# Norms ahead of a projection: early pieces of one weight unit by tiles 0+1, 2 and 3, and the second unit's cast moved behind the last tile

## The chip, the core and the metric

The kernel runs on one core of a Trainium2 chip. The metric is the device time of one execution in microseconds. Work is spread over TensorE (matmuls and transposes), VectorE, ScalarE, GpSimd and the queues that issue DMAs (SyncE's for the weights, ScalarE's for small tables). All operands are fp32; the large matmuls read operands that are split into a high part rounded to fp32r and a low part, the rest.

## What is computed

A sequence of 512 tokens of width 1024 goes through two layers of a mixer (gated recurrence, latent attention, memory attention, each with its gate), and then one block of feed-forward, neighbourhood attention with pooling, feed-forward again and a gated side input. Cut to what matters here, the norms and the projections that follow them:

```python
for l in range(DEPTH):                       # DEPTH = 2
    h = x @ w_in[l]
    ...
    y = y @ w_out[l]
    x = _layernorm(DEEPNORM_ALPHA * x + y, ln_g[l], ln_b[l])
...
f = swiglu(rms_norm(h, ffn1_pre_g[i]), ffn1_w_gate[i], ffn1_w_up[i], ffn1_w_down[i])
h = h + 0.5 * rms_norm(f, ffn1_post_g[i])
m = hybrid_mixer(rms_norm(h, mix_pre_g[i]), w_in[i], ...)
h = h + rms_norm(m, mix_post_g[i])
f = swiglu(rms_norm(h, ffn2_pre_g[i]), ffn2_w_gate[i], ffn2_w_up[i], ffn2_w_down[i])
h = h + 0.5 * rms_norm(f, ffn2_post_g[i])
e = (p[i] @ ple_w_proj[i]) * jax.nn.sigmoid(rms_norm(h, ple_pre_g[i]) @ ple_w_gate[i])
h = h + rms_norm(e, ple_post_g[i])
```

## The kernel before

**Tiling.** The 512 tokens are four tiles of 128 (T = 4), the width of 1024 is eight k-tiles of 128. `xs` holds the residual stream by tokens. `xh` and `xl` hold the high and the low part of the normed operand with the width on the partitions, so each tile of tokens is transposed before a projection can read it.

**Blocks, units, pieces.** A projection is a list of `Block`s with up to 512 output columns. Its weights come in units of four k-tiles, `raw` to `wh` and `wl`. A piece is one unit times one of four output banks `j`: per k-tile three matmuls (L880 high by high, L881 and L882 high by low both ways). In a block of kind "tr" the weights are the stationary operand and the tokens move, 512 columns at a time; in kind "nat" a tile of tokens is stationary and 512 weight columns move.

**The way of a unit.** SyncE's queue loads it into `raw[u % 2]` (L810) once the low parts of the unit before the last are made. ScalarE casts it to `wh[u % 3]`, four casts (L1224, in `prepare`), and GpSimd subtracts, four times, to give `wl` (L829). TensorE waits at each k-tile of the first bank for the low part (L862).

**The norms.** There are five norms with a turn of the operand. Norms 1 and 2 are layer norms at the end of the two mixer layers (norm 2 has an rms norm of the next part added, `pre`), norms 3, 4 and 5 are "post" norms (behind the first feed-forward, the mixer and the second feed-forward), each followed by an rms norm with the next part's gain. The next block is "tr" behind norms 1 to 4, and "nat" (the `ple_gate` block) behind norm 5. Behind norm 3 the operand is written in another order of tokens (`by_columns`).

Each engine follows a list of steps that `norm_order` (L221) writes out by hand. Per tile t: VectorE adds up the last matmuls (evac), applies the gain (L1946 or L1950), ScalarE takes the squares and the root (root, L1479 or L1489), VectorE scales and adds to the stream (x, L1958 or L1961), ScalarE takes squares and root of the second norm (root2, L1496), VectorE scales by it in two halves (n, L1969), TensorE transposes each half (t, L1126, "the turn"), ScalarE copies it to `xh` (high, L1504 or L1507), VectorE subtracts to give `xl` (low, L1979 or L1985). Each engine takes its list strictly in order. `turn(t)` waits for n(t) (without a second norm for x(t)) and, from tile 2 on, for low(t - 2), as the transposes use the same banks.

TensorE's list mixes the turns with the last block's pieces ("part") and with pieces of the next block ("early"), in three lots: one before turn(2), one between turn(2) and turn(3), one behind turn(3). Before the change, the early pieces are those over the first half of the tokens (tiles 0 and 1), of both of the next block's units: 8 pieces with 256 moving columns in a "tr" block, 4 whole pieces (j = 0 and 1 of both units) in a "nat" block. In a post norm the lots are a quarter, a half and a quarter of them, in a layer norm a half, a quarter and a quarter. All the pieces over the second half of the tokens follow, when the operand is complete.

ScalarE's list has two entries ("units", n), at which the n-th of the next block's units is cast: unit 0 early in the list, unit 1 ahead of root(3), the last tile's:

```python
act = [root(0), root2(0), [("units", 0)], root(1), high(0), root2(1), root(2), high(1), root2(2),
       [("units", 1)], root(3), root2(3), high(2), high(3)]            # layer norms, L270
...
act.append([("units", 1), ("root", t)] if t == last else [("root", t)])   # post norms, L282
```

## Time and profile before

| | |
|---|---|
| median of 3 runs | 2132.84 us (2132.53 to 2134.81) |
| the profiled execution, own time | 2135.72 us |
| its span | 2133.9 us, 33452 instructions |
| granted TensorE clock | 0.998 |
| weights and tables read | 192.41 MB, 91 GB/s over the span |

The busy times are those of one profiled execution. A matmul's end is modelled and overlaps the next one's start, so what a matmul costs in a stream is the distance of two starts, not its duration. A weight load (PEld) is shown on a row of its own; each matmul has one ahead of it. In the timelines, rows of the same instruction that follow each other are merged ("x4"), with the time from the first start to the last end.

### The profile page before, as it was taken

How to read it: one execution, taken by the hardware profiler on the slowest of the kernel's cores; microseconds unless marked ns; L12 is line 12 of the kernel's file. 1: busy time of each engine (PE TensorE's matmuls, PEld its weight loads, DVE VectorE, ACT ScalarE, POOL GpSimd, SP SyncE). 2: the span in 40 equal slices, each digit the busy share in tenths (PEclk: the TensorE clock that was granted, in tenths of full speed). 3: DMA queues.
4: the chain of work that ended last, by engine and by line, in shares of the span. 5: the costliest groups of instructions: out<-in, count | busy, mean ns of one | idle time of the engine just before them, and what ended most of it. 6: DMA issues, size and time to landing. Idle time of an engine off the chain costs nothing.

```text
span 2133.9 us, 33452 instructions
## 1 busy us (share of the span) xinstructions
PE 2097.6 (98%) x13804; PEld 1738.6 (81%) x13804; DVE 897.0 (42%) x1639; ACT 789.2 (37%) x1607; POOL 884.5 (41%) x688
## 2 busy tenths in 40 slices
PE   8999999999999999999999999999999999999998
PEld 7878887778978888778888888888888888888876
DVE  6074465525265465535432211443422622222264
ACT  4423325554423235555422222344423432222244
POOL 4543433232443433232454444343444345444433
PEclk9999999999999999999999999999999999999999
DMA  6422223122221222122242322232232133332222
GB/s 242 165 78 80 77 67 99 40 80 79 80 81 60 96 67 92 47 77 72 70 148 79 114 94 90 89 131 83 63 115 99 60 103 105 108 113 88 96 69 89
DMA packets 98679, 196.65 MB, mean 92 GB/s; under 512 B 3680, under 2 KB 12256, under 8 KB 98144
## 3 DMA queue, kind: packets, MB, share of 16 engines
q1 hardware_dynamic: 95072, 183.25, 26.3%
q10 hardware_dynamic: 3456, 11.27, 1.5%
q8 instruction: 109, 1.79, 0.3%
q14 instruction: 42, 0.34, 0.1%
HBM read 192.41 MB, written 2.10 MB: 91 GB/s over the span
## 4 chain that ended last, share of the span: by engine, by line
PE 61%; DVE 5%; ACT 2%; issue 0%; DMA 0%; DVEq 0%; ACTq 0%
PE ps L880 18%; PE ps L881 18%; PE ps L882 18%; DVE work L1969 1%; DVE xs L1961 1%; PE ps L989 1%; DVE work L1950 1%; PE ps L1066 1%; PE ps L997 0%; PE ps L1006 0%; PE ps L1149 0%; DVE xl L1985 0%; DVE side L1608 0%; PE ps L1169 0%; ACT work L1496 0%
## 5 line engine op out<-in xcount | busy, mean ns | idle before, releaser
L829 POOL TENSOR_TENSOR wl<-raw,wh 128x512 fp32r<-128x512 f32 (+2 forms) x684 | 884.3, 1317 | 1224.6 <-ACT wh L1224 1214.5
L1224 ACT CAST wh<-raw 128x512 fp32r<-128x512 f32 (+2 forms) x692 | 379.9, 603 | 765.8 <-PE ps L882 665.0
L880 PE MATMUL ps<-xh,wh 128*128 128x512 f32 (+1 forms) x1376 | 514.5, 374 | 1.2 <-issue 1.2
L882 PE MATMUL ps<-xh,wl 128*128 128x512 f32 (+1 forms) x1376 | 509.0, 370 | 0.0
L881 PE MATMUL ps<-xl,wh 128*128 128x512 f32 (+1 forms) x1376 | 508.5, 370 | 0.0
L880 PEld LDWEIGHTS ps<-xh,wh 128*128 128x128 f32 x1376 | 259.3, 188 | 46.4 <-issue 3.9
L882 PEld LDWEIGHTS ps<-xh,wl 128*128 128x128 f32 x1376 | 259.1, 188 | 44.5
L881 PEld LDWEIGHTS ps<-xl,wh 128*128 128x128 f32 x1376 | 259.3, 188 | 42.2
L880 PE MATMUL ps<-wh,xh 128*128 128x512 f32 (+1 forms) x608 | 239.1, 393 | 0.2 <-issue 0.2
L882 PE MATMUL ps<-wh,xl 128*128 128x512 f32 (+1 forms) x608 | 234.4, 385 | 0.0
L881 PE MATMUL ps<-wl,xh 128*128 128x512 f32 (+1 forms) x608 | 234.3, 385 | 0.0
L880 PE MATMUL ps<-wh,yh 128*128 128x512 f32 x496 | 198.5, 400 | 2.6 <-POOL wl L829 2.2
L882 PE MATMUL ps<-wh,yl 128*128 128x512 f32 x496 | 194.0, 391 | 0.0
L881 PE MATMUL ps<-wl,yh 128*128 128x512 f32 x496 | 193.9, 391 | 0.0
L1612 DVE TENSOR_TENSOR work<-ps,work 128x512 f32<-128x512 f32 x44 | 30.3, 688 | 380.6 <-PE ps L882 380.6
L880 PEld LDWEIGHTS ps<-wh,xh 128*128 128x128 f32 x608 | 114.1, 188 | 22.5 <-issue 1.4
L882 PEld LDWEIGHTS ps<-wh,xl 128*128 128x128 f32 x608 | 114.1, 188 | 21.9
L881 PEld LDWEIGHTS ps<-wl,xh 128*128 128x128 f32 x608 | 114.2, 188 | 20.4 <-issue 0.2
L880 PEld LDWEIGHTS ps<-wh,yh 128*128 128x128 f32 x496 | 93.6, 189 | 22.7 <-issue 3.2
L882 PEld LDWEIGHTS ps<-wh,yl 128*128 128x128 f32 x496 | 93.5, 189 | 20.0
L881 PEld LDWEIGHTS ps<-wl,yh 128*128 128x128 f32 x496 | 93.6, 189 | 18.6
L1608 DVE TENSOR_TENSOR side<-side,ps 128x512 f32<-128x512 f32 x88 | 59.3, 686 | 106.1 <-PE ps L882 103.4
(261 smaller groups left out, 2429.1 us busy)
## 6 DMA issues: line engine op xcount, KB each, us to landing
raw<-w_in SPq DMA_DIRECT2D x58, 1024.0 KB, 5.2
raw<-w_out SPq DMA_DIRECT2D x20, 1024.0 KB, 5.0
raw<-f1g SPq DMA_DIRECT2D x10, 1024.0 KB, 5.1
raw<-f1u SPq DMA_DIRECT2D x10, 1024.0 KB, 5.1
raw<-f1d SPq DMA_DIRECT2D x10, 1024.0 KB, 5.1
raw<-f2g SPq DMA_DIRECT2D x10, 1024.0 KB, 5.1
raw<-f2u SPq DMA_DIRECT2D x10, 1024.0 KB, 5.1
raw<-f2d SPq DMA_DIRECT2D x10, 1024.0 KB, 5.1
```

The lines of the kernel that those rows point to most:

```text
L829: pool.tensor_tensor(wl[s], raw[:, u % 2, k, 0:b.width], wh[s].bitcast(F32), ALU.subtract).then_inc(low_done, 1)
L880: pe.matmul(o, still[0], move[0], start=k0 + k == 0, stop=False)
L881: pe.matmul(o, still[0], move[1], start=False, stop=False)
L882: mm = pe.matmul(o, still[1], move[0], start=False, stop=k0 + k == b.ktiles - 1)
L989: mm = pe.matmul(ps[:, 4 + h, 0:width], q_heads[:, 2 * p + h, cut], k_heads[:, p, h, 0:width], start=True, stop=True)
L1066: mm = pe.matmul(ps[o:o + 32, 4 + h, at:at + n], K[:, h, own:own + 32], right, start=True, stop=True)
L1224: act.copy(wh[:, v % 3, k, 0:width], raw[:, v % 2, k, 0:width]).then_inc(high_done, 1)
L1608: ins = dve.tensor_copy(dst, src) if first else dve.tensor_tensor(dst, dst, src, ALU.add)
L1612: link(dve.tensor_tensor(tmp, src, SG[:, j, :], ALU.mult))
L1950: step_done(dve.tensor_tensor(normed[:, t, :], facc[:, t, :], gain2_b[:, 0, :], ALU.mult))
L1961: step_done(dve.scalar_tensor_tensor(out=xt, in0=normed[:, t, :], scalar=r, in1=xt, op0=ALU.mult, op1=ALU.add))
L1969: step_done(dve.scalar_tensor_tensor(out=dst, in0=xs[:, t, cut], scalar=stat[:, 28 + t:29 + t], in1=gain2_b[:, 1, cut] if e.gain == "work2 ...
```

## The change

In `norm_order`, both ("units", 1) entries move to the end of ScalarE's list, behind high(3). In the layer order high(2) also moves ahead of root2(3), and low(2) ahead of n(3), as the post order has them already.

On TensorE, the early pieces are now those of the next block's first unit alone. In a "tr" block they run first over tiles 0 and 1 (256 moving columns), then over tile 2 (128), and over tile 3 (128) when the operand is complete; behind that come the four pieces of the second unit, over all 512 tokens. Lot by lot: a post norm has two pieces over tiles 0 and 1, then two more with one over tile 2, then three over tile 2; a layer norm three, then one with two over tile 2, then two. In a "nat" block the lots are one whole piece each (j = 0, 1, 2), and j = 3 and the second unit follow. Ahead of the first piece over tiles 0 and 1 TensorE waits for high(1) and low(1), as before; ahead of the first over tile 2 for high(2) and low(2); ahead of the rest for the whole operand.

```diff
-                   ready(3), n(2), x(3)]
-            dve += [n(3), low(2), low(3)] if pre else [low(2), low(3)]
+                   ready(3), n(2), x(3), low(2), n(3), low(3)]
             act = [root(0), root2(0), [("units", 0)], root(1), high(0), root2(1), root(2), high(1), root2(2),
-                   [("units", 1)], root(3), root2(3), high(2), high(3)]
+                   root(3), high(2), root2(3), high(3), [("units", 1)]]
...
-                act.append([("units", 1), ("root", t)] if t == last else [("root", t)])
+                act.append([("root", t)])
...
-            act.append(high(last))
+            act += [high(last), [("units", 1)]]
...
-                        if half is not None:
-                            tokens = slice(half * SEQ // 2, (half + 1) * SEQ // 2)
+                        if part is not None:
+                            tokens = slice(part[0] * P, part[1] * P)
...
+            def begin(b, long):
+
+                front = [pc for pc in b.pieces() if pc[1] == 0]
+                back = [(pc, None) for pc in b.pieces() if pc[1]]
+                if b.kind == "nat":
+                    front = [(pc, None) for pc in front]
+                    return front[:1], front[1:2], front[2:3], front[3:] + back
+                two, third, fourth = ([(pc, part) for pc in front] for part in ((0, 2), (2, 3), (3, 4)))
+                n = 3 if long else 2
+                return two[:n], two[n:] + third[:n - 1], third[n - 1:], fourth + back
...
-                    def half_written():
-
-                        pe.wait_ge(act_step, e.act + act_at["high", 1, 1])
-                        pe.wait_ge(dve_step, e.dve + dve_at["low", 1, 1])
+                    def tile_written(t):
+
+                        pe.wait_ge(act_step, e.act + act_at["high", t, 1])
+                        pe.wait_ge(dve_step, e.dve + dve_at["low", t, 1])
...
-                            for pc in lots[key[1]]:
-                                piece(pc, 0, half_written)
+                            for pc, part in lots[key[1]]:
+                                b, unit, j = pc
+                                if j == 0 and (part is None or part[0] == 0):
+                                    piece(pc, part, lambda: tile_written(1))
+                                elif j == (2 if part is None else 0):
+                                    piece(pc, part, lambda: tile_written(2))
+                                else:
+                                    piece(pc, part)
```

## Rows read from the trace of the kernel before

**Rows 1.** The page's first part (busy us, share, instructions) and a costliest group.
```profile
PE 2097.6 (98%) x13804; PEld 1738.6 (81%) x13804; DVE 897.0 (42%) x1639; ACT 789.2 (37%) x1607; POOL 884.5 (41%) x688
...
L829 POOL TENSOR_TENSOR wl<-raw,wh 128x512 fp32r<-128x512 f32 (+2 forms) x684 | 884.3, 1317 | 1224.6 <-ACT wh L1224 1214.5
```

**Rows 2.** TensorE's waits: us in total, times, longest us.
```profile
PE ps L1126 <- DVE work L1969: 5.8, 8, 1.2
```

**Rows 3.** Timeline of TensorE, norm 1: start us, us, instruction.
```profile
541.84 0.28 PE L881 MATMUL ps<-xl,wh 128*128 128x256 f32 x1
...
547.35 0.28 PE L882 MATMUL ps<-xh,wl 128*128 128x256 f32 x1
...
566.47 0.40 PE L880 MATMUL ps<-xh,wh 128*128 128x512 f32 x1
...
588.03 0.39 PE L882 MATMUL ps<-xh,wl 128*128 128x512 f32 x1
```

**Rows 4.** Timeline of the weight loads, norm 1, behind an idle moment.
```profile
541.62 0.19 PEld L880 LDWEIGHTS ps<-xh,wh 128*128 128x128 f32 x1 [0.28 <-issue]
541.73 0.19 PEld L881 LDWEIGHTS ps<-xl,wh 128*128 128x128 f32 x1
```

**Rows 5.** The same timeline, norm 2: the first two loads of turn(3).
```profile
1037.55 0.20 PEld L1126 LDWEIGHTS ps<-ident,work 128*128 128x128 f32 x2 [1.39 <-DVE work L1969]
```

**Rows 6.** Weight loads grouped by form: busy us, mean ns, idle before.
```profile
L880 PEld LDWEIGHTS ps<-xh,wh 128*128 128x128 f32 x1376 | 259.3, 188 | 46.4 <-issue 3.9
...
L1066 PEld LDWEIGHTS ps<-work 128*32 128x32 f32 x3584 | 44.3, 110 | 20.5 <-issue 11.6 <-DVE work L1896 7.4 <-DVE work L1876 1.4
```

**Rows 7.** Timeline of TensorE: fp32 matmuls of 128 columns (one takes 0.27).
```profile
183.42 1.17 PE L1090 MATMUL ps<-work 128*128 128x128 f32 x9
```

**Rows 8.** Busy time by stretch, norms 1 to 5: us, TensorE busy, clock, DMA, GB/s.
```profile
541.65:566.47 24.82, 24.82 (x209) 1.00 0.27 86
1026.20:1053.11 26.91, 25.49 (x209) 1.00 0.20 60
1394.50:1421.28 26.78, 25.55 (x209) 1.00 0.47 155
1698.69:1725.59 26.90, 25.50 (x208) 1.00 0.20 59
2066.72:2093.49 26.77, 24.54 (x112) 1.00 0.25 80
```

**Rows 9.** Timeline of TensorE, norm 3: turn(2)'s second half, turn(3).
```profile
1398.76 0.65 PE L1126 MATMUL ps<-ident,work 128*128 128x128 f32 x4 [0.69 <-DVE work L1969]
...
1405.71 1.32 PE L1126 MATMUL ps<-ident,work 128*128 128x128 f32 x8 [0.53 <-DVE work L1969]
```

**Rows 10.** Timeline of VectorE, norm 3, tiles 1, 2 and 3.
```profile
1389.13 1.42 DVE L1969 SCALAR_TENSOR_TENSOR work<-xs,stat,work 128x512 f32<-128x512 f32 x2
1390.46 1.22 DVE L1950 TENSOR_TENSOR work<-side,work 128x1024 f32<-128x1024 f32 x1
...
1391.79 1.28 DVE L1961 SCALAR_TENSOR_TENSOR xs<-work,stat,xs 128x1024 f32<-128x1024 f32 x1
1392.99 1.41 DVE L1979 TENSOR_TENSOR xl<-ps,xh 128x256 fp32r<-128x256 f32 x4
...
1395.82 2.88 DVE L1969 SCALAR_TENSOR_TENSOR work<-xs,stat,work 128x512 f32<-128x512 f32 x2
1398.63 2.29 DVE L1950 TENSOR_TENSOR work<-side,work 128x1024 f32<-128x1024 f32 x1
...
1401.03 2.12 DVE L1961 SCALAR_TENSOR_TENSOR xs<-work,stat,xs 128x1024 f32<-128x1024 f32 x1
```

**Rows 11.** Timeline of ScalarE, norm 3: the second unit's casts.
```profile
1394.49 2.17 ACT L1224 CAST wh<-raw 128x512 fp32r<-128x512 f32 x4
```

**Rows 12.** Timeline of GpSimd, norm 3: the second unit's subtractions.
```profile
1395.17 6.90 POOL L829 TENSOR_TENSOR wl<-raw,wh 128x512 fp32r<-128x512 f32 x4 [18.51 <-ACT wh L1224]
```

**Rows 13.** Timeline of ScalarE's queue behind norm 5.
```profile
2080.89 0.34 ACTq L1281 DMA_DIRECT2D work<-post_gains  x1
```

## What I predict, and why

> **What bounds the kernel now.** I read the page's first part, then TensorE's waits, then the timelines around the five norms. TensorE is busy for 98% of the span [rows 1]; whatever changes the time must change either what its matmuls take or the few places where it stands still. In the list of its waits the reader is to look for the line of the turns (the transposes of L1126 that bring the normed rows into xh and xl): 5.8 us in eight waits, all on VectorE's step n, L1969 [rows 2]. That is the one item of the list that this change works on.
>
> Next, five stretches, one per norm, each from the first matmul that reads the new operand to the end of the early and rest pieces of the next block's two weight units [rows 8]. The first four hold the same work: 192 matmuls of 256 columns and 16 transposes. The first takes 24.82 us and is gapless (busy 24.82); the others take 26.91, 26.78 and 26.90. So 2.09, 1.96 and 2.08 us are stalls. The fifth (next block "nat", 96 matmuls of 512 columns) takes 26.77 with 24.54 busy.
>
> Where the stalls lie: norm 3 stops for 0.69 us inside the turn of tile 2 and 0.53 us before the turn of tile 3 [rows 9]; the timeline counts a stop from the modelled end of the last matmul, which overlaps the next by some 0.2 us, so the stream loses a little more than these figures say, and I go by the stretches. Why they are there: VectorE's chain for tile 3 is late. For tile 1 the pair of n steps takes 1.42 us, gain 1.22, x 1.28; for the next tiles the same three take 2.88, 2.29 and 2.12 [rows 10], and the one thing that differs is GpSimd's four subtractions for the second weight unit, which run from 1395.17 to 1402.07 over just these [rows 12]. That is 3.4 us in all (1.46 + 1.07 + 0.84). These subtractions follow ScalarE's four casts at 1394.49, 2.17 us long [rows 11], which the order puts ahead of root(3).
>
> **Part 1: the second unit is cast behind high(3).** Nothing is added or taken away: four casts and, through them, four GpSimd subtractions move. Removed from ahead of root(3): 2.17 us of ScalarE and 3.4 us of slowing on VectorE. Rebuilt for norm 3, from n(2) at 1395.82 [rows 10]: n(2) to 1397.2, gain(3) to 1398.4, x(3) (0.2 for the reciprocal, 1.28) to 1399.9, low(2) (1.41) to 1401.3; before, turn(3) began at 1405.71 [rows 9], 2.56 us behind the end of x(3) (1401.03 + 2.12), with root2(3) and the first half of n(3) between and low(2) beside root2(3); the same 2.5 us put the halves of n(3) at about 1402.4 and 1403.1. TensorE: 24 matmuls from 1394.50, turn(2) at 1397.5 without a stop (n(2) is done), then by part 2 its third lot until 1402.6, turn(3) about 0.1 late for its second half. So of norm 3's 1.96 us some 0.2 stay: 1.8 saved. Norm 4 is built alike (1.9). Norm 2, in the layer order, has low(2) moved ahead of n(3); its pieces last until after n(3) too, 2.09 - 0.2 = 1.9 saved. Norm 1 has nothing to give.
>
> Norm 5 has less cover, for its lots are now one whole piece each: lot 0 ends at 2069.55 (12 x 0.227 + start), turn(2) at 2070.4, one piece to 2073.2, and n(3)'s first half is there 7.9 us after the stretch begins as in norm 3, at 2074.6: a stop of 1.4, and 0.2 between the halves. Then six pieces of 12 x 0.2269 = 2.72 us end at about 2092.1 against 2093.49: 1.4 saved. Sum: 1.9 + 1.8 + 1.9 + 1.4 = 7.0 us.
>
> What the moved casts now stand in front of: on ScalarE the next block's casts and, in norm 5, the load whose DMA is issued at 2080.89 [rows 13]; high(3) would end near 2076.8, the casts 2.2 later, so it is issued near 2079.0, not later than before. On GpSimd the second unit's last subtraction ends about 1.1 (high(3), as two casts) + 0.54 (the first cast, 2.17 over four [rows 11]) + 4 x 1.32 [rows 1] = 6.9 us behind turn(3), at the slowed pace of 1.7 each (6.90 over four [rows 12]) 8.5. TensorE wants the second unit after lot 2 and the fourth-tile pieces: 84 narrow matmuls (9.2 us) in a post norm, 72 (7.9 us) in a layer norm, and its last k-tile two us later still; in norm 5 5.5 us, and its last k-tile 7.6. Covered everywhere at 1.3; at 1.7 norm 5 alone loses 0.9. SP's load into the second raw buffer waits for those subtractions, so it starts some 8 us later; it has the whole of that unit and the next (over 20 us) to land, and costs nothing.
>
> **Part 2: the first unit alone runs ahead, by tiles 0+1, 2, 3.** The count of matmuls stays at 192 per "tr" norm and so does the number of columns, but their widths change: before 192 of 256; after 48 of 256 and 96 of 128 (unit 0), 48 of 512 (unit 1). From starts: 256 columns take (547.35 - 541.84)/46 = 0.1198 us each, 512 take (588.03 - 566.47)/95 = 0.2269 [rows 3]. Those two lie on a line of 0.418 ns per column, on which 128 columns would take 0.066. No fp32r matmul of 128 columns is in the trace, so this is the unknown price.
>
> What speaks for a floor: each matmul has its own weight load of 128 columns. After an idle moment, when nothing holds them up, two such loads start at 541.62 and 541.73, 0.11 us apart [rows 4], and the second one starts before the first matmul has finished anything. In the same position two loads for transposes stand 0.06 apart ((0.20 - 0.14) [rows 5]), so the distance is what a load occupies, not an issue time. The load's recorded length also grows from 110 ns at 32 columns to 188 at 128 [rows 6], 0.81 ns per column, or 104 ns of 128. Hidden behind 256 columns (0.120) it shows nowhere; behind 128 columns (0.066) it cannot hide. The nearest row by shape, the fp32 matmuls of 128 columns with the same kind of load, runs at (1.17 - 0.27)/8 = 0.112 [rows 7]. I take 0.110; ends: 0.066 below, 0.120 above (no dearer than 256 columns).
>
> The Trainium skill (TensorE: Matmul & The Clock Gate, section LDWEIGHTS) puts a load at its column count over 1.2 GHz, 107 ns for 128 by that estimate, which speaks against narrowing the matmuls; the 0.11 in [rows 4] agrees. The same page's section Back-to-back issue gap gives 81 ns for a sustained stream of loads and 128-column matmuls; by that estimate the sum of this part would be +5.7 us and the time 2131.5, no change that can be measured.
>
> One "tr" norm: before 192 x 0.1198 = 23.00; after 48 x 0.1198 + 96 x 0.110 + 48 x 0.2269 = 5.75 + 10.56 + 10.89 = 27.20, or +4.2. Four of them: +16.8 us (0.120: +20.6; 0.066: 0.0). The fifth norm's pieces are whole before and after: nothing.
>
> New waits: the tile-2 pieces wait for low(2). Behind them on TensorE stands turn(3) and behind that ScalarE's high(3). On VectorE low(2) comes right ahead of n(3), and turn(3) needs n(3); the piece of 12 (or 24) narrow matmuls fits in while root2(3) runs. In norm 3 the wait is met at 1401.3, when TensorE arrives at 1401.25: free to 0.1. If high(2) were late, it costs at most what the old stalls did.
>
> **Sum.** +16.8 - 7.0 = +9.8 us. The profiled span of 2133.9 becomes 2143.7 (run 2135.7 to 2145.5), and that run lies 2.9 above the median of the runs shown, an offset I keep: 2132.84 + 9.8 = 2142.6.
>
> **Rivals.**
> - A. The forecast, narrow matmuls held at 0.108 to 0.120 by their loads: 2141 to 2147 with the stalls gone. For it: the two load distances and the fp32 rows. Chance 0.68.
> - B. The other side, faster: loads are pulled so far ahead that 128 columns run on the line, 0.066. The place is the 96 narrow matmuls of each of four norms, the price zero, and what is left is the 7.0 us of stalls: 2125.8. It decides from 0.073 us per matmul downwards (4 x 96 x 0.007 = 2.7 us, which leaves over 4 us of gain). Against it: the 0.11 in [rows 4], with nothing in the way. Chance 0.12.
> - C. Half hidden: loads overlap one another in part, and the price is halfway between 0.066 and 0.110, 0.088. Then +2.1 per norm, +8.4 - 7.0 = +1.4: 2134.2, no change that can be measured; the skill's 81 ns would be of this kind. Chance 0.12.
> - D. The change does not do what it says: the early pieces before turn(3) are fewer (6 instead of 8 halves), the new wait and GpSimd's subtractions now over low(3) keep half of the stalls: +16.8 to +20.6 - 3.5: 2146 to 2150. Chance 0.08.
>
> **How the numbers follow.** About 0.2% (4.3 us) is what a measurement of this kernel can tell from no change. Faster by more is B alone: 0.12. Within it C and the edge of A: 0.13. Slower: the rest, 0.75. The likeliest case gives 2142.6; the range of 2131 to 2149 takes in A, C and most of D and leaves out B and the far end of D.
>
> **What would show it.** TensorE's starts of 128-column matmuls at L880 to L882: 0.108 to 0.12 apart, loads back to back; if 0.066, B. The stretches of norms 1 to 4: 29.0 for all (24.8 + 4.2, plus 0.2), norm 5 25.4. The L1126 waits on L1969 under 2.5 us in all. VectorE's L1969, L1950 and L1961 for tiles 2 and 3 back at 1.4, 1.2 and 1.3, and GpSimd's four subtractions behind turn(3). A wait of L880 on L829 in norm 5 would show the second unit late. The forecast is wrong if the narrow matmuls run below 0.095, or if stalls outlive the move.

## The result, and the profile after

The changed kernel takes 2146.26 us (median of 4 runs, 2143.64 to 2146.74), the kernel before beside it 2133.81 (2132.53 to 2134.81). The ratio is 1.0054, with a 95% interval of 1.0042 to 1.0066: between 9.0 and 14.1 us slower, 11.5 at the middle; the two medians lie 12.45 us apart. The forecast was 2142.6 us in a range of 2131 to 2149, slower with a chance of 0.75, by +9.8.

The profiled execution took 2143.64 us. The page of its profile, first part (busy us, share, instructions), against [rows 1]; its span is 2141.8 us:

```profile
PE 2111.7 (99%) x13804; PEld 1748.0 (82%) x13804; DVE 881.8 (41%) x1639; ACT 789.0 (37%) x1607; POOL 875.0 (41%) x688
```

The same 13804 matmuls keep TensorE busy for 14.1 us more, while VectorE is busy for 15.2 us less and GpSimd for 9.5 us less. So the change did both things at once: it took the collision away from VectorE and GpSimd, and it made TensorE's own work dearer.

TensorE's waits of the changed kernel (us in total, times, longest us), against the 5.8 us in eight waits of [rows 2]:

```profile
PE ps L1144 <- DVE work L1987: 1.2, 1, 1.2
```

One wait for VectorE's step n is left of eight (L1144 and L1987 are the old L1126 and L1969). The five norms, in the view of busy time by stretch (length in us; busy us, with counts, of TensorE, its weight loads, VectorE, ScalarE and GpSimd; granted clock, DMA share, GB/s), against [rows 8]; norm 4 is as norm 3:

```profile
539.24:568.80 29.56, 29.37 (x209) 27.33 (x209) 6.22 (x10) 11.58 (x22) 15.06 (x12) 1.00 0.23 72
1028.46:1058.06 29.60, 29.42 (x208) 27.34 (x209) 9.00 (x16) 14.51 (x27) 15.10 (x12) 1.00 0.18 54
1399.44:1428.69 29.25, 29.25 (x209) 27.34 (x210) 11.55 (x22) 10.09 (x27) 10.57 (x12) 1.00 0.49 169
...
2076.41:2101.74 25.33, 24.13 (x112) 19.66 (x113) 10.53 (x16) 14.06 (x27) 8.54 (x7) 1.00 0.25 84
```

| us | norm 1 | norm 2 | norm 3 | norm 4 | norm 5 | sum |
|---|---|---|---|---|---|---|
| before | 24.82 | 26.91 | 26.78 | 26.90 | 26.77 | 132.18 |
| after | 29.56 | 29.60 | 29.25 | 29.24 | 25.33 | 142.98 |
| difference | +4.74 | +2.69 | +2.47 | +2.34 | -1.44 | +10.80 |
| forecast | 29.0 | 29.2 | 29.2 | 29.2 | 25.4 | 142.0 |

The two spans differ by 7.9 us only, 2.9 less than the stretches. Of that, 2.41 us lie ahead of norm 1, which begins at 539.24 instead of 541.65 although nothing up to there was changed; that belongs to the one execution, not to the change (in the other runs of this document norm 1 begins between 538.45 and 542.19). The stretches, which are free of it, give 10.8 us, the ratio 11.5 and the medians 12.45.

Now the price itself. Timeline of TensorE in the changed kernel, norm 1 (start us, us, instruction), with the matmuls of 128 moving columns:

```profile
545.81 0.28 PE L876 MATMUL ps<-xh,wl 128*128 128x256 f32 x1
546.27 0.30 PE L874 MATMUL ps<-xh,wh 128*128 128x128 f32 x1 [0.19 <-issue]
...
549.93 0.28 PE L875 MATMUL ps<-xl,wh 128*128 128x128 f32 x1
...
557.75 0.27 PE L876 MATMUL ps<-xh,wl 128*128 128x128 f32 x1
557.86 0.45 PE L874 MATMUL ps<-xh,wh 128*128 128x512 f32 x1
558.15 0.40 PE L875 MATMUL ps<-xl,wh 128*128 128x512 f32 x1
```

From 549.93 to 557.75 there are 70 distances: 7.82 / 70 = 0.1117 us per matmul, against 0.1198 for 256 columns and 0.2269 for 512 in [rows 3]. Half the columns save a fifteenth of the time. The two ends of this fence matter too. The first narrow matmul starts 0.46 behind its forerunner where 0.12 is usual, a stop of 0.34, and the first wide one behind the narrow ones takes 0.29 (557.86 to 558.15) instead of 0.227. The timeline of the weight loads shows the same pace:

```profile
550.77 0.19 PEld L874 LDWEIGHTS ps<-xh,wh 128*128 128x128 f32 x1
550.88 0.19 PEld L875 LDWEIGHTS ps<-xl,wh 128*128 128x128 f32 x1
```

They start 0.11 us apart, as the two of [rows 4] did, and so do the ones before and behind them. Each matmul has one load, so this does not yet tell which of the two holds the other; e6 does.

VectorE around the last tile of norm 3, timeline of the changed kernel:

```profile
1400.76 1.42 DVE L1987 SCALAR_TENSOR_TENSOR work<-xs,stat,work 128x512 f32<-128x512 f32 x2
1402.09 1.22 DVE L1968 TENSOR_TENSOR work<-side,work 128x1024 f32<-128x1024 f32 x1
...
1403.42 1.28 DVE L1979 SCALAR_TENSOR_TENSOR xs<-work,stat,xs 128x1024 f32<-128x1024 f32 x1
```

These are the three steps that took 2.88, 2.29 and 2.12 in [rows 10]; they are back at the pace of tile 1. The turn of tile 3 in the same norm starts without a stop, where [rows 9] has 0.53 (timeline of TensorE):

```profile
1407.50 1.07 PE L1144 MATMUL ps<-ident,work 128*128 128x128 f32 x8
```

### The profile page after: what moved, and what is told of

Read it like the earlier page. It is cut to its first block, busy times and chain, and to the rows that moved or that the text cites. A ratio compares the mean times of both kernels' runs of the same rounds, so it can differ in the third digit from the quotient of the medians.

```text
span 2141.8 us, 33453 instructions
## 1 busy us (share of the span) xinstructions
PE 2111.7 (99%) x13804; PEld 1748.0 (82%) x13804; DVE 881.8 (41%) x1639; ACT 789.0 (37%) x1607; POOL 875.0 (41%) x688
## 4 chain that ended last, share of the span: by engine, by line
PE 66%; DVE 1%; ACT 1%; issue 0%; DVEq 0%
PE ps L874 20%; PE ps L875 20%; PE ps L876 20%; PE ps L1003 1%; PE ps L1144 1%; PE ps L1080 1%; PE ps L1011 0%; PE ps L1020 0%; PE ps L1167 0%; PE ps L1187 0%; PE ps L1176 0%; PE ps L1056 0%; PE ps L1038 0%; DVE xs L1979 0%; DVE work L1987 0%
## 5 line engine op out<-in xcount | busy, mean ns | idle before, releaser
L828 POOL TENSOR_TENSOR wl<-raw,wh 128x512 fp32r<-128x512 f32 (+2 forms) x684 | 874.8, 1304 | 1240.5 <-ACT wh L1242 1230.9
L874 PE MATMUL ps<-xh,wh 128*128 128x512 f32 (+2 forms) x1376 | 520.5, 378 | 1.6 <-issue 1.6
L876 PE MATMUL ps<-xh,wl 128*128 128x512 f32 (+2 forms) x1376 | 514.8, 374 | 0.0
L875 PE MATMUL ps<-xl,wh 128*128 128x512 f32 (+2 forms) x1376 | 514.4, 374 | 0.0
```

What stands on the lines that cost most here:

```text
L828: pool.tensor_tensor(wl[s], raw[:, u % 2, k, 0:b.width], wh[s].bitcast(F32), ALU.subtract).then_inc(low_done, 1)
L874: pe.matmul(o, still[0], move[0], start=k0 + k == 0 and (part is None or part[0] == 0), stop=False)
L875: pe.matmul(o, still[0], move[1], start=False, stop=False)
L876: mm = pe.matmul(o, still[1], move[0], start=False, stop=k0 + k == b.ktiles - 1)
```

## The experiments

Three questions were open behind the result. Is the price of a narrow matmul its weight load (and not, say, a fixed cost of any matmul)? Is it GpSimd's work or ScalarE's that slowed VectorE? And does one part of the change pay if the other is left out? The theory: the load of 128 stationary columns occupies about 0.11 us whatever moves; GpSimd's subtractions slow VectorE; the move of the casts is worth about 7 us and the cut of the columns costs about 17. The rivals: a fixed time per matmul; the casts on ScalarE, or the order of VectorE's steps, as what slowed VectorE; and stalls that stay for another reason.

The times of e1 to e8 are one execution each, beside one of the kernel before on the same chip (2132.08 us beside e1 to e4, 2136.28 beside e5 to e8), so I read them by their stretches.

| us | norm 1 | norm 2 | norm 3 | norm 4 | norm 5 | sum |
|---|---|---|---|---|---|---|
| before | 24.82 | 26.91 | 26.78 | 26.90 | 26.77 | 132.18 |
| after | 29.56 | 29.60 | 29.25 | 29.24 | 25.33 | 142.98 |
| e1, late pieces 128 + 128 | 29.79 | 31.87 | 31.72 | 31.85 | 26.47 | 151.69 |
| e2, late pieces 64 + 192 | 29.78 | 31.85 | 31.74 | 31.84 | 26.23 | 151.44 |
| e3, rest in one part of 256 | 26.07 | 28.01 | 27.44 | 28.79 | 25.35 | 135.66 |
| e4, after with the casts early | 29.58 | 32.66 | 44.02 | 34.31 | 30.16 | 170.73 |
| e5, casts early, subtractions late | 29.58 | 29.61 | 29.24 | 29.25 | 25.34 | 143.03 |
| e7, before with casts behind root(3) | 24.83 | 28.66 | 27.40 | 27.37 | 26.15 | 134.41 |
| e8, the change in norm 5 alone | 24.83 | 26.89 | 26.72 | 26.88 | 25.34 | 130.66 |

### e1: the kernel before, its late pieces split in two

The order of everything stays that of the kernel before; of the pieces over the second half of the tokens, which follow the norm, those of a "tr" block's first unit (`pc[1] == 0`) are cut into two parts of 128 moving columns.

```diff
                     for pc in half_pieces(e, 1) if e.begun else e.pieces():
-                        piece(pc, half=1 if e.begun else None)
+                        if e.begun and e.kind != "nat" and pc[1] == 0:
+                            piece(pc, half=1, sub=(256, 384))
+                            piece(pc, half=1, sub=(384, 512))
+                        else:
+                            piece(pc, half=1 if e.begun else None)
```

> The kernel before, with one edit: behind the norms 1 to 4, the four rest pieces of the first unit (256 moving columns) run as two of 128. Same columns, 48 matmuls of 256 replaced by 96 of 128 per norm, nothing else. Weight loads bind (A): 128 columns cost 0.111 us from start to start, so a norm grows by 96 x 0.111 - 48 x 0.120 = 4.9 us, four norms 19.6 us. Columns bind (B, on the line through 256 and 512 columns): 0.066 each, +0.6 us per norm, 2.4 us in all.

It took 2153.91 us against 2132.08. Timeline of TensorE, norm 1, the first of the 96 narrow matmuls and the first matmul behind them:

```profile
554.92 0.22 PE L886 MATMUL ps<-xh,wh 128*128 128x128 f32 x1
...
565.60 0.33 PE L886 MATMUL ps<-xh,wh 128*128 128x256 f32 x1
```

(565.60 - 554.92) / 96 = 0.111 us. Here 48 matmuls of 256 columns became 96 of 128, which cost 4.97, 4.96, 4.94 and 4.95 us in norms 1 to 4: 19.8 in all, with 48 x (2 x 0.1117 - 0.1198) = 4.97 per norm expected from the distances of the changed kernel. Norm 1, which had no stall before and has none here, shows it cleanest: the price of the cut is there without any move of casts or tiles.

### e2: the same, split 64 and 192

```diff
+                            piece(pc, half=1, sub=(256, 320))
+                            piece(pc, half=1, sub=(320, 512))
```

> As the split into 128 and 128, but 64 and 192 columns. If the load of 128 weight columns is the floor, both widths cost 0.11 us and the sum is the same +4.9 us per norm. If a narrow matmul costs by its columns and a fixed part, 64 columns take 0.04 and 192 0.093 us on the line, +0.6 us per norm; if the price at 128 were one point of a curve (0.111 at 128, 0.120 at 256), 64 would be about 0.107 and 192 about 0.116, which the floor tells from itself only by 192 against 64: equal within 0.003 for the floor.

Timeline of TensorE, norm 1, where the 64 columns end and the 192 begin:

```profile
552.72 0.28 PE L886 MATMUL ps<-xh,wh 128*128 128x64 f32 x1
...
553.28 0.28 PE L888 MATMUL ps<-xh,wl 128*128 128x64 f32 x1
...
553.57 0.27 PE L887 MATMUL ps<-xl,wh 128*128 128x192 f32 x1
553.68 0.28 PE L888 MATMUL ps<-xh,wl 128*128 128x192 f32 x1
```

64 columns take (553.28 - 552.72) / 5 = 0.112, 192 take 0.11. So from 64 to 192 columns the time is flat, and the stretches are those of e1 within 0.03 in norms 1 to 4. It is a floor, not a slope that has begun to bend. What it is a floor of, e1 and e2 do not tell: a fixed time per matmul would look the same.

### e6: seven shapes of matmul, measured by themselves

Behind norms 1 to 4, ahead of the block's remaining pieces, 24 matmuls of each of seven shapes go into a bank that nothing reads.

```diff
+                        for c, n in ((128, 128), (64, 128), (32, 128), (128, 64), (64, 64), (64, 256), (128, 256)):
+                            for i in range(24):
+                                pe.matmul(ps[0:c, 4, 0:n], wh[:, u % 3, i % 4, 0:c], xh[:, i % 8, 0:n],
+                                          start=i == 0, stop=i == 23)
```

> The kernel before plus 7 x 24 fp32r matmuls behind each of norms 1 to 4, into a bank that nothing reads: stationary columns x moving columns 128x128, 64x128, 32x128, 128x64, 64x64, 64x256, 128x256. Distances of two starts if the load of the stationary binds (0.83 ns per column plus 4): 0.111, 0.066 (by the moving columns on the line), 0.066, 0.106, 0.057, 0.120, 0.120. If every fp32r matmul has a floor of its own, whatever it loads: 0.111, 0.111, 0.111, 0.106, 0.106, 0.120, 0.120.

It took 2192.77 us with all the extra matmuls. Timeline of TensorE behind norm 1. The form reads rows times stationary columns, then the output's partitions and the moving columns; each row is the inner part of one group, with its count:

```profile
552.59 2.28 PE L906 MATMUL ps<-xh,wh 128*128 128x128 f32 x19
...
555.11 1.18 PE L906 MATMUL ps<-xh,wh 128*64 128x128 f32 x17
...
556.49 1.18 PE L906 MATMUL ps<-xh,wh 128*32 128x128 f32 x17
...
558.12 2.06 PE L906 MATMUL ps<-xh,wh 128*128 128x64 f32 x17
...
560.63 1.16 PE L906 MATMUL ps<-xh,wh 128*64 128x64 f32 x17
...
562.12 2.33 PE L906 MATMUL ps<-xh,wh 128*64 128x256 f32 x19
...
564.86 2.44 PE L906 MATMUL ps<-xh,wh 128*128 128x256 f32 x19
```

A row's time less that of one matmul (0.27 or 0.28; 0.22 for the forms at 0.06), over the count less one, is the distance:

| stationary columns | 64 moving | 128 moving | 256 moving |
|---|---|---|---|
| 128 | 0.112 | 0.112 | 0.120 |
| 64 | 0.059 | 0.060 | 0.114 |
| 32 | | 0.060 | |

This settles it. With 128 stationary columns, 64 and 128 moving columns cost the same; with half the stationary columns the same 128 moving ones cost 0.060, half as much. A fixed time per matmul would have left 0.11 there. And with 64 stationary columns 128 moving ones run on what is near the straight line of [rows 3], so the matmul itself is not slower when it is narrow. Nor is it the amount of output: 64 moving columns with 128 stationary ones (0.112) write as many results as 128 with 64 (0.060). A matmul costs about the longer of its load and its columns: the load is 0.112 at 128 stationary columns, the columns 0.060 at 128 and 0.114 at 256. Near the crossing the rule is not exact, since 256 moving columns take 0.120 with 128 stationary ones, more than either alone. The Trainium skill (TensorE: Matmul & The Clock Gate, section LDWEIGHTS) puts a load at its column count over 1.2 GHz, by that estimate 107 ns for 128 and 53 for 64; the 0.112 agrees within 5 ns, and so would the 0.059 within 6 ns. Whether the 0.059 is a load, though, or a time that no fp32r matmul falls below, these shapes do not tell, as none has fewer than 64 columns on both sides.

### e3: the change with halves in place of quarters

Tiles 0 and 1 of the first unit run ahead as in the change, but the rest waits for the whole operand, in one part of 256 columns. The number of matmuls and their widths are then those that keep clear of the floor.

```diff
-                two, third, fourth = ([(pc, part) for pc in front] for part in ((0, 2), (2, 3), (3, 4)))
+                two, rest = ([(pc, part) for pc in front] for part in ((0, 2), (2, 4)))
                 n = 3 if long else 2
-                return two[:n], two[n:] + third[:n - 1], third[n - 1:], fourth + back
+                return two[:n], two[n:], [], rest + back
```

> The changed kernel without narrow matmuls: behind norms 1 to 4 the first unit runs in two parts of 256 columns (tiles 0+1 early, tiles 2+3 when the operand is complete), the second unit whole and cast behind high(3). Work per norm 24.8 - 0.6 us. If the price of the change is the narrow matmuls and its gain the faster chain on VectorE, VectorE's n, gain and x for tiles 2 and 3 stay at 1.4, 1.2 and 1.3 us, and the stalls come back for want of cover: 1.2 us ahead of turn(3) and 1.9 behind it, norms 2 to 4 about 27.4 us each (changed kernel 29.2 to 29.6, before 26.8 to 26.9), norm 1 about 26. If the narrow matmuls were cheap and something else cost the time, it stays near 29.

It took 2137.77 us. By stretch (columns as above):

```profile
541.98:568.05 26.07, 24.46 (x161) 22.36 (x161) 6.23 (x10) 11.67 (x22) 15.14 (x12) 1.00 0.25 82
```

The price of the narrow matmuls is gone (TensorE busy 24.46, against 29.37 after), but stops take its place, in norm 1 too, where there were none before: 26.07 - 24.46 = 1.6. Norms 1 and 3 are as expected, norm 2 is 0.6 above the 27.4 and norm 4 1.4 above. In norm 4 the granted clock was 0.94 (the other four: 1.00), and TensorE was busy for 26.36 us there against 24.91 in norm 3:

```profile
1700.61:1729.40 28.79, 26.36 (x160) 23.82 (x161) 9.30 (x15) 14.63 (x27) 14.88 (x12) 0.94 0.18 56
```

Norm 3 shows where the stops are (timeline of TensorE):

```profile
1403.66 1.32 PE L1144 MATMUL ps<-ident,work 128*128 128x128 f32 x8 [0.95 <-DVE work L1987]
...
1406.55 0.36 PE L874 MATMUL ps<-xh,wh 128*128 128x256 f32 x1 [1.57 <-ACT xh L1522]
```

Between turn(2) and turn(3), and again behind turn(3), there is too little that may run. VectorE is as quick here as after (1.41, 1.22 and 1.29 for the three steps of norm 3). So the narrow pieces of the change are cover, but cover that costs about what it hides: to cut 12 matmuls of 256 columns lets 12 x 0.1117 = 1.34 us of them run early and adds 12 x (2 x 0.1117 - 0.1198) = 1.24 us. With no narrow matmul at all, norms 1 to 4 are 4.9 us longer than before (110.31 against 105.41), some 1.5 of it by norm 4's clock; norm 5 alone is shorter.

### e4: the change with the casts back in their old place

```diff
             act = [root(0), root2(0), [("units", 0)], root(1), high(0), root2(1), root(2), high(1), root2(2),
-                   root(3), high(2), root2(3), high(3), [("units", 1)]]
+                   [("units", 1)], root(3), high(2), root2(3), high(3)]
...
-                act.append([("root", t)])
+                act.append([("units", 1), ("root", t)] if t == last else [("root", t)])
...
-            act += [high(last), [("units", 1)]]
+            act.append(high(last))
```

> The changed kernel with the second unit's casts back ahead of root(3), all pieces as changed. If these casts and the subtractions behind them are what slows VectorE's chain, n, gain and x for tiles 2 and 3 are back at 2.9, 2.3 and 2.1 us, turn(2) stops 0.9 and turn(3) some 3 us (less early work than in the kernel before), norms 2 to 4 about 33 us and the whole about +15 us over the changed kernel with norm 5. If the move was worth little, the norms stay within 1 us of 29.3.

It took 2173.69 us, 27 us more than the changed kernel. Norm 2 at 32.66 is as expected; norm 3 at 44.02 is far off. VectorE's n(2), timeline of norm 3:

```profile
1406.16 2.88 DVE L1987 SCALAR_TENSOR_TENSOR work<-xs,stat,work 128x512 f32<-128x512 f32 x2
```

The gain and x(3) behind it take 2.29 and 2.12: the three slow times of [rows 10] are back. Behind them comes low(2), for which TensorE's first narrow piece now waits, and the stop is followed by something that no theory of mine had. By stretch within norm 3:

```profile
1404.84:1414.90 10.06, 7.04 (x56) 6.62 (x57) 9.87 (x12) 6.14 (x15) 6.90 (x4) 1.00 0.12 30
...
1417.70:1440.00 22.30, 22.30 (x96) 21.35 (x95) 1.51 (x4) 3.46 (x11) 5.59 (x8) 0.50 0.42 154
```

TensorE had worked for 7.04 of 10.06 us; then the granted clock fell from 1.00 to 0.50 (2.4 to 1.2 GHz) and stayed there for over 22 us. Timeline of TensorE, at the stop and at the lower clock:

```profile
1414.91 0.30 PE L874 MATMUL ps<-xh,wh 128*128 128x128 f32 x1 [2.33 <-issue]
...
1419.01 0.41 PE L874 MATMUL ps<-xh,wh 128*128 128x128 f32 x1
1419.22 0.41 PE L875 MATMUL ps<-xl,wh 128*128 128x128 f32 x1
```

A narrow matmul takes 0.21 there. Against the changed kernel norm 2 gives 3.1 us, at a clock of 1.00; norms 3 to 5 give 14.8, 5.1 and 4.8, at 0.73, 0.95 and 0.94. What the casts' early place costs without the clock is thus read from norm 2; the rest goes with the lower clock, and that the stops brought it about is my reading of one execution, not shown. In this execution part 2 without part 1 cost 41.6 us (2173.69 - 2132.08) in place of 11.5, much of it by the clock; by norm 2 alone it is still 3.1 us in one norm, so the two parts belong together.

### e5: casts early, subtractions late

ScalarE's casts are back where they were before the change, but GpSimd waits for high(3) ahead of the second unit's subtractions.

```diff
+                if u in late_lows:
+                    pool.wait_ge(act_step, late_lows[u])
```

(with e4's three edits of ScalarE's list, and `late_lows[unit]` set to the count at which `high(3)` of that norm is done)

> The changed kernel with the second unit's casts back ahead of root(3), as in the run with the early casts, but GpSimd made to wait for high(3) before it subtracts for that unit. If GpSimd's subtractions slow VectorE, its n, gain and x for tiles 2 and 3 stay at 1.4, 1.2 and 1.3 us and norms 2 to 4 take 29.2 to 29.8, as in the changed kernel. If it is ScalarE's casts ahead of root(3) that hold the chain, they take 31 or more, with the chain's steps waiting on the root.

It took 2146.31 us, and its stretches are those of the changed kernel within 0.02. ScalarE's casts, VectorE's steps and GpSimd's subtractions in norm 3, three timelines:

```profile
1401.74 2.17 ACT L1250 CAST wh<-raw 128x512 fp32r<-128x512 f32 x4
```

```profile
1403.08 1.42 DVE L1995 SCALAR_TENSOR_TENSOR work<-xs,stat,work 128x512 f32<-128x512 f32 x2
```

```profile
1411.75 7.74 POOL L836 TENSOR_TENSOR wl<-raw,wh 128x512 fp32r<-128x512 f32 x8 [27.83 <-ACT xh L1530]
```

The casts run just ahead of and into n(2), as before the change, and VectorE is quick all the same (the gain behind n(2) takes 1.22, x(3) 1.28). e4 and e5 differ only in GpSimd's wait, and VectorE's three steps are slow in the one and quick in the other. The place of the casts on ScalarE is worth nothing; what counts is when GpSimd subtracts. ScalarE as the cause is out.

### e7: the kernel before, with the casts behind root(3)

If the 2.17 us of casts ahead of root(3) were most of the delay, moving them behind that one step would pay.

```diff
-            act = [root(0), root2(0), [("units", 0)], root(1), high(0), root2(1), root(2), high(1), root2(2),
-                   [("units", 1)], root(3), root2(3), high(2), high(3)]
+            act = [root(0), root2(0), [("units", 0)], root(1), high(0), root2(1), root(2), high(1), root2(2)]
+            act += [root(3), [("units", 1)], root2(3), high(2), high(3)] if pre else [[("units", 1)], root(3), high(2), high(3)]
...
-                act.append([("units", 1), ("root", t)] if t == last else [("root", t)])
+                act.append([("root", t), ("units", 1)] if t == last else [("root", t)])
```

> The kernel before with one edit in ScalarE's order: in the norms with a second norm (2 to 5) the second unit's casts stand behind root(3) in place of ahead of it; its pieces run as before. VectorE's n for tile 2 is then over before GpSimd subtracts, so it takes 1.4 us and turn(2) has no stop (0.9 less); the subtractions now slow x(3) and low(2), and the second unit's pieces wait up to 1.5 us for them. I expect norms 2 to 4 at 25.8 us each (26.8 before), 3 us less in all; if the late subtractions cost as much as they spare, no change.

It took 2138.70 us and missed its forecast: norms 2 to 4 came to 28.66, 27.40 and 27.37, where I had 25.8. Timelines of norm 3: VectorE, then GpSimd, then TensorE.

```profile
1401.03 2.12 DVE L1961 SCALAR_TENSOR_TENSOR xs<-work,stat,xs 128x1024 f32<-128x1024 f32 x1
...
1404.90 2.85 DVE L1969 SCALAR_TENSOR_TENSOR work<-xs,stat,work 128x512 f32<-128x512 f32 x2
```

```profile
1400.24 6.96 POOL L829 TENSOR_TENSOR wl<-raw,wh 128x512 fp32r<-128x512 f32 x4 [21.03 <-ACT wh L1224]
```

```profile
1407.26 0.39 PE L880 MATMUL ps<-xh,wh 128*128 128x256 f32 x1 [1.04 <-POOL wl L829]
```

n(2) is at 1.42 again, but the subtractions now fall on x(3) and n(3) in place of n(2), the gain and x(3): the collision is moved, not removed (norm 2 had a clock of 0.94 besides). And the early pieces of the kernel before read the second unit between turn(2) and turn(3), so TensorE meets each k-tile of it as GpSimd finishes it, 1.74 us apiece (6.96 / 4). That names a link that the text of the forecast did not: the casts can go behind the last tile only because the early pieces no longer touch the second unit. Where the early pieces read both units, moving the casts back puts TensorE's wait in the place of VectorE's. Part 1 needs part 2's choice of one unit, though not its narrow columns, as e3 shows.

### e8, f1 and f2: the change in norm 5 alone

The only norm in which the change cuts no columns is the fifth (whole pieces of the "nat" block). The kernel before with the casts and the whole-piece lots of the change there, and nothing else touched:

```diff
-                act.append([("units", 1), ("root", t)] if t == last else [("root", t)])
+                act.append([("units", 1), ("root", t)] if t == last and turned != 3 else [("root", t)])
...
-            act.append(high(last))
+            act += [high(last), [("units", 1)]] if turned == 3 else [high(last)]
...
+                if e.next_block.kind == "nat":
+                    e.tiles = 3
...
+                    if e.tiles == 3:
+                        lots = early[:1], early[1:2], early[2:]
```

> The kernel before with the change in norm 5 alone, whose next block is of kind nat and has no narrow matmuls: early pieces are the first unit's j = 0, 1, 2, one per lot, and the second unit is cast behind high(3). Norm 5 takes 25.3 us in place of 26.8, the stop ahead of the next block's second projection (0.6 us) goes, and the other norms are as before: 1.4 to 2 us less in all.

> The kernel before with the change in norm 5 alone, as in the single look, now timed in five rounds. In the look norm 5 took 25.34 us in place of 26.77 and the stop behind it was gone. If no cost shows elsewhere, the kernel is 1.4 to 2.2 us faster than before, a ratio of 0.9990 to 0.9993, at the edge of what the rounds can tell; if the look's 5 us were real, 0.9975.

The one execution, e8, took 2131.00 us. Timed in five rounds, the same kernel (f1) has a median of 2131.82 us (2130.51 to 2134.73) against 2133.73 (2132.05 to 2136.45): 0.9992, with an interval of 0.9983 to 1.0001. Its norm 5 takes 25.33 us, as after. So 1.4 us are saved by the trace and 1.9 by the medians, and the interval just takes in no change. The stretch itself is shorter in every run that has the change there (25.33 to 25.35); in those that leave norm 5 alone it is 26.23 (e2) to 26.77 (before), so 0.9 to 1.4 us are gained in it. What is left in that norm is one stop, and f2 was made to fill it: the third whole piece is cut in two by k-tiles, which keeps all 512 columns, and its first half goes ahead of turn(3).

```diff
                             for pc in lots[key[1]]:
-                                piece(pc, 0, half_written)
+                                piece(pc, 0, half_written, (2, 3) if e.tiles == 3 and key[1] == 2 else None)
+                            if e.tiles == 3 and key[1] == 1:
+                                piece(early[2], 0, half_written, (0, 1))
```

> As the kernel with norm 5 alone changed, but the third early piece (j = 2) is cut by its k-tiles: two k-tiles ahead of turn(3), two behind it. A cut by k leaves every matmul at 512 columns, so it costs nothing by itself, while a cut by columns down to 128 costs what the loads take. The wait ahead of turn(3) (1.35 us) is filled, up to 0.3 us of waiting for low(2); behind turn(3) about 0.5 us of waiting for the last tile comes back. Norm 5 at 24.6 to 24.9 us in place of 25.34.

Timelines of TensorE in norm 5, f1 and then f2:

```profile
2071.29 1.32 PE L1132 MATMUL ps<-ident,work 128*128 128x128 f32 x8 [1.21 <-DVE work L1975]
...
2088.57 0.39 PE L884 MATMUL ps<-wh,xl 128*128 128x512 f32 x1
```

```profile
2072.52 1.10 PE L1134 MATMUL ps<-ident,work 128*128 128x128 f32 x8
...
2088.68 0.39 PE L884 MATMUL ps<-wh,xl 128*128 128x512 f32 x1
2089.68 0.47 PE L882 MATMUL ps<-wh,yh 128*128 128x512 f32 x1 [0.61 <-ACT work L1255]
```

The stop at the turn is filled. From the stretch's start (2064.49 in f2, 2063.47 in f1) to the start of the last matmul of the pieces it is 24.19 us in f2 and 25.10 in f1, 0.91 sooner. But the next projection's operand (yh, from ScalarE) is not there yet: a stop of 2089.68 - 2088.68 - 0.23 = 0.77 follows, and the stretch ends at 25.19. The gain of 0.9 shrinks to 0.14, and the 24.6 to 24.9 us that I expected were missed; the median of 2131.68 us, 0.9991 (0.9982 to 1.0000), is that of f1. The bound of this norm is by now the arrival of the next operand, not the turn.

## Why the prediction was right, and where it was not

**The price of narrow matmuls** (part 2, rival A) held. The forecast took 0.110 us from the distance of two loads and the fp32 rows; it measured 0.1117. Over 4 x 96 matmuls the 0.0017 make 0.65 us. Rival B (0.066) and rival C (0.088) are out: with fp32r and 128 stationary columns no stream of matmuls in the traces runs below 0.11. The Trainium skill (TensorE: Matmul & The Clock Gate, section Back-to-back issue gap) gives 81 ns for a stream of loads and 128-column matmuls; this case measured 112 ns, and the measurement decides. e6 shows that the load is the cause and e1 that the cut costs this much with nothing else changed.

One leg of the forecast's price did not carry, though. The fp32 matmuls of [rows 7] say next to nothing of a load, because their columns alone account for nearly all of the 0.112. Timelines of TensorE before the change, fp32 matmuls of 512 and of 256 moving columns:

```profile
365.71 3.59 PE L968 MATMUL ps<-work 128*128 128x512 f32 x8
477.12 1.89 PE L1024 MATMUL ps<-side,work 128*128 128x256 f32 x8
```

One of them lasts 0.59 and 0.38, so they start (3.59 - 0.59)/7 = 0.429 and (1.89 - 0.38)/7 = 0.216 apart, 0.84 ns per column, twice the fp32r price of [rows 3]. At 128 columns that makes 0.107 with no floor at all. The turns fit this: their loads start only 0.06 apart in [rows 5], and yet the eight fp32 transposes of norm 3 above take (1.07 - 0.27)/7 = 0.114 each. That these rows named the right number for the fp32r ones was luck; what spoke for the load were [rows 4] and [rows 6] alone.

**The stalls** (part 1) went as forecast. In norms 3 and 4 nothing is left of 1.96 and 2.08 us: 5.75 + 96 x 0.1117 + 10.89 + 1.82 for the turns (24.82 - 23.00) is 29.18, and the stretches are 29.25 and 29.24. The forecast had kept 0.2 of stops in each. Norm 2 equals norm 1 within 0.04 us, so its 2.09 are gone as well. VectorE is back at 1.42, 1.22 and 1.28, and e5 beside e4 shows that GpSimd's subtractions had slowed it, as the forecast argued from one coincidence in time.

**The new wait was the step that failed.** "In norm 3 the wait is met at 1401.3, when TensorE arrives at 1401.25: free to 0.1" was worked out for a post norm and applied to all. In norm 3 it was met exactly so: low(2) runs from 1404.62 for 1.41 us, to 1406.03, and the first narrow matmul starts at 1406.16 without a stop. In a layer norm the lots differ (three of the four two-tile pieces lie ahead of turn(2)), so only 12 matmuls of 256 columns, 1.44 us, lie between turn(2) and the first piece that needs low(2), while high(2) and low(2) take longer. Timelines of norm 1, ScalarE and then VectorE:

```profile
544.26 1.08 ACT L1525 CAST xh<-ps 128x512 fp32r<-128x512 f32 x2 [2.31 <-PE ps L1144]
```

```profile
544.88 1.29 DVE L2003 TENSOR_TENSOR xl<-ps,xh 128x512 fp32r<-128x512 f32 x2 [1.41 <-ACT xh L1525]
```

low(2) ends at 546.17, TensorE is through its 256-column matmuls at 545.93 and starts at 546.27. It loses 0.34 us in norm 1 and as much in norm 2 (1035.04 to 1035.50 by starts, 0.34 over the usual 0.12): 0.7 us in all. Begun 0.2 before the turn is through, the two steps take 1.9 us to 546.17; that sum was not made for the layer norms.

**Small terms.** The first wide matmul behind narrow ones takes 0.29 instead of 0.227, some 0.06 per norm, and was not in the sum. Together 0.65 + 0.7 + 0.25, less the 0.6 that the forecast had kept as stops in norms 2 to 4, are 1.0; norms 1 to 4 came out at 117.65 for a forecast of 116.6, 1.05 more.

**Norm 5** came out at 25.33 for 25.4. The stop at turn(3) is 1.35 by starts for a forecast of 1.4 (2082.65 to 2084.23, less 0.23). But the forecast's 1.4 hides two things of unequal kind. Of the old 26.77 us, 0.60 were a stop ahead of the next projection (timeline of TensorE before the change, norm 5's end; 2092.66 to 2093.49 less 0.23), and it is gone after, where the next projection starts at once. So the norm's own pieces were done 0.84 sooner, and 0.60 came from behind them. GpSimd's 1.7 us per subtraction, at which this norm would have lost 0.9, did not come: its four take 5.02 us, 1.26 each, as nothing on VectorE collides with them there.

```profile
2086.77 5.02 POOL L828 TENSOR_TENSOR wl<-raw,wh 128x512 fp32r<-128x512 f32 x4 [27.93 <-ACT wh L1242]
```

**Rival D** (half of the stalls stay) is out by the stretches, though the time it gave, 2146 to 2150, holds the measured 2146.26. The time alone would not have told the two apart, since A's 2141 to 2147 holds it too: it is the stretches and the wait list that tell A from D.

**The sum.** +9.8 forecast, +10.8 by the stretches, +11.5 by the ratio, +12.45 by the medians. The interval of the ratio, 9.0 to 14.1, holds all of them; where the 0.7 to 1.7 us beyond the stretches lie is open.

Not tried: letting the high by high matmuls of tile 2 start on high(2) alone, which might give back the 0.34 in norms 1 and 2; loads shared between two narrow matmuls of the same stationary operand; and any mix of 256 and 128 columns other than those above. Open: why the clock fell in norm 3 of e4 for over 22 us, and little or not at all in norms 2, 4 and 5 (1.00, 0.95 and 0.94), with stops of 2.8, 3.0 and 4.5 us; each is one execution.

## What to carry to other kernels

Before cutting the moving side of a matmul to make work available sooner, look at what its weight load occupies: here 128 stationary columns hold the slot for 0.112 us, so anything narrower is paid as if it were some 240 moving columns (0.1117 on the line of [rows 3]), and the cover so gained costs about what it hides. When one engine's steps take twice their usual time in one place, look for what another engine does just then, and move that; but ask first who reads the moved result, since e7 only moved the wait. And once a stop is filled, check what the engine needs next (f2), because the gain ends where the next operand arrives.

## What the runs showed of the hardware that I had not expected

- The floor under narrow matmuls is flat: 64, 128 and 192 moving columns all take 0.11 us with 128 stationary columns; 32 stationary columns are no cheaper than 64 at 128 moving ones (0.060 both), so that there the moving columns seem to be what counts.
- An fp32 matmul takes nearly twice as long as an fp32r one of the same width (0.429 against 0.227 us at 512 moving columns, 0.216 against 0.120 at 256), so that at 128 both take 0.112: two fp32 matmuls of 128 cost 0.224 in place of 0.216, two fp32r ones 0.224 in place of 0.120.
- GpSimd and VectorE slow one another down, not only one the other: GpSimd's subtraction goes from 1.26 us (norm 5 after) to 1.73 (norm 3 before) while VectorE's steps go from 1.42 to 2.88 (the pair), 1.22 to 2.29 and 1.28 to 2.12.
- At the halved clock the floor doubles as well: in e4 a matmul of 128 columns takes 0.21 us, twice 0.11. In e3, norm 4, a stretch with a clock of 0.94, matmuls of 256 columns take the same 0.21 for a while (timeline of TensorE):

```profile
1711.55 0.41 PE L875 MATMUL ps<-xl,wh 128*128 128x256 f32 x1
1711.76 0.41 PE L876 MATMUL ps<-xh,wl 128*128 128x256 f32 x1
```

- A few stops near each other may cost far more than they last; one execution shows it. In e4, 3.0 us of stops in 10 us were followed by over 22 us at half the clock, and norm 3 came out 14.8 us longer than in the changed kernel.
